# Sample memory attention of a decoder step: group order of its key turns, mixer outputs turned between its steps, and the next head's sample values made inside the state loop

## The chip, the cores and the metric

One core of one Trainium2 chip runs the whole program. The metric is device time in microseconds (us) of one execution; the time of a kernel is the median of its runs. Engines are named as in the profile: PE is TensorE (PEld its weight loads), DVE VectorE, ACT ScalarE, POOL GpSimd, SP SyncE.

## What is computed

One inference step of a two-layer decoder trunk in float32, for 512 prompt tokens and 64 sample tokens (8 sequences of 8), together 576 token columns. Layer 0 (mixer A) is: half SwiGLU, then from one input projection both an mLSTM matrix memory (4 heads of 192) and a memory cross-attention (4 heads of 64 over 256 memory rows), their outputs side by side through one projection `w_out`, then half SwiGLU. Layer 1 (mixer B) has stick-breaking attention in place of the mLSTM. The two parts that the change touches are, in short:

```
mlstm_chunk (per head, per sequence):
  w     = exp(dlog - m_t) * (q k^T)
  num   = w v + (C q) * w_inter ;  h = num / den
  C_new = decay * C + sum_s w_end[s] * v[s] k[s]^T
memory_attention (per layer; memory K/V differ per sample sequence):
  p = softmax(q k_mem^T / 8) ;  out = p v_mem
x = x + concat(o * rms_norm(h), memory_out) @ w_out
```

## The kernel before

The program is written by hand for each engine, with semaphores; each engine runs its instructions in the order in which they are written, so that order is the schedule. Large products are three float32r products of split operands (high by high, high by low, low by high), accumulated in PSUM; ACT makes a high part by a copy, DVE the low part by a subtraction. PSUM has 8 banks of 512 columns.

**State stage of layer 0** (`mla_pe`, `mla_act`, `mla_dve`), a loop over 4 heads. On PE, per head: spread a row (L1981, L1982), wait for the last head's states, q·k for five key blocks into banks 0 to 2 (L1991, one semaphore at the end), spread the sample values to 128 rows in bank 4 (L2031), turn the first pair of states (L2003), then, once DVE has made the weights `w_all` and `w_pad`, the numerators (L2037, L2042), turns of the keys (L2047, L2052), the prompt state (L2062, bank 0), and a loop over four pairs of sample sequences: numerators of the pair (L2014), turn of the next pair (L2003), updates of the pair (L2076, banks 1 and 2). DVE makes the exponents (L2151 to L2154), ACT their exponentials (L2085), then DVE makes the weighted sample value rows `wv_rows` (L2171, L2173), the weights `w_all` (L2178) and `w_pad` (L2179), copies, and one state update for each of 8 sequences (L2204), then the division (L2209 to L2213). ACT copies turned states (L2095).

**Memory attention** (`mem_attention_pe`, `_act`, `_dve`), once for each layer: four prompt blocks first; then 8 sample sequences. For sequence b PE turns its keys (L2280: four 128x128 transposes into bank b%2), ACT copies them to `kt` (L2362, two buffers), and PE makes the scores (L2291: two products of 128x32 weights by 256 columns, which land in rows 32*(b%4) of bank 2 or 4). The PE order is turn b+1, then scores b. The keys of sequences 4 to 7 are loaded by POOL (L2495) into buffers that the turns of 0 to 3 leave. Softmax is done for groups of four sequences: maxima (L2458, DVE), exponentials (L2367, ACT), division (L2461, L2462, DVE), turn of the weights (L2299, PE), copy (L2372, ACT), outputs (L2309: 8 products of 128x32 weights by 256 columns into bank 7, the four row groups following each other within each of two accumulation steps), copy (L2377), turn of the outputs (L2316). The last head's root (L2111, with a table load) stands on ACT behind the second key copy of layer 0.

**Turned mixer outputs** (`ha_pe`, `ha_act`, `ha_dve`), behind the memory attention of layer 0: for k in 0 to 5, PE turns 128 columns of `o_nat` for five token tiles (L2517) into one of three pairs of banks, ACT makes the high part (L2525), DVE the low part (L2531). PE starts it only when the memory attention's low parts are all there (`ma_out_lo`), and `w_out` only when all six low parts are there.

**w_out** (`out_pe`, L637 in `product`): four tiles of 256 output columns; a tile is 8 input chunks x 2 halves x 3 products x 2 token halves = 96 matmuls; tile 0 uses banks 0 to 3, tile 1 banks 4 to 7. While tile 0 runs, ACT and DVE split the weights of tile 1 (L609, L616); behind a tile DVE adds it to x (L1180).

## Time and profile before

| | us |
|---|---|
| three runs | 2524.32, 2514.63, 2523.37; median 2523.37 |
| the profiled execution, its own time | 2516.51 |
| its span in the profile | 2514.9 |
| granted TensorE clock, mean over the span | 0.975 of full |
| state stage of layer 0 (four heads) | about 683 to 805 |
| memory attention of layer 0 | 805.1 to 849.9 |
| turned mixer outputs | 850.0 to 858.5 |
| w_out of layer 0 begins | 858.5 |
| memory attention of layer 1, sample part | 1892.0 to 1910.5 |

Rows of the timeline give start, length, engine, line, operation, what is written from what, shapes, a count, and in brackets how long the engine had been idle before and what released it. Rows of the chain of waits give start, length, engine, what is written and the line; they follow the work that ended last. PE with no bracket had work all along. The granted clock is a share of 2.4 GHz: 0.50 is 1.2 GHz.

### The profile page before, as it was taken

The page shows a single profiled execution, that of the slowest core. Times are in us where ns is not written, and L with a number is a line of the kernel's source. Part 1 is how long each engine was busy: PE and PEld are TensorE (multiplying, and loading weights), DVE is VectorE, ACT ScalarE, POOL GpSimd, SP SyncE. Part 2 cuts the span into 40 slices and gives each one's busy share as a digit, 9 for nine tenths or more (in the row PEclk, how much of TensorE's full clock was granted, in tenths as well). Part 3 has the DMA queues.
Part 4 walks back from the last instruction along what each step waited for, and adds up shares of the span by engine and source line. Part 5 has one row for each costly group of instructions (what it writes and reads, how often), then busy time and mean ns, then how long its engine had stood idle before and what let it go on. Part 6 is the DMA issues. An engine that isn't in the chain of part 4 may idle for free.

```text
span 2514.9 us, 42099 instructions
## 1 busy us (share of the span) xinstructions
PE 2393.3 (95%) x17899; PEld 2276.0 (91%) x17899; DVE 1746.3 (69%) x2243; ACT 1009.2 (40%) x1403; POOL 114.1 (5%) x231
## 2 busy tenths in 40 slices
PE   6999999999988899999999999999999889999998
PEld 6999999999866699999999899999985569999998
DVE  6878678785257358778694588786855536877866
ACT  5434233543324444334243443342436635333422
POOL 1000000000034000000000100000101110000000
PEclk9999999999888899999999999999999989999999
DMA  5233232222224123322323132232412231322332
GB/s 185 59 110 99 60 117 68 71 65 87 62 69 121 55 68 93 93 85 74 111 85 112 63 111 75 85 100 86 143 59 80 92 109 51 110 76 85 98 87 72
DMA packets 293342, 221.95 MB, mean 88 GB/s; under 512 B 15590, under 2 KB 285166, under 8 KB 293156
## 3 DMA queue, kind: packets, MB, share of 16 engines
q1 hardware_dynamic: 283300, 186.29, 24.7%
q0 software_dynamic: 9856, 32.99, 3.9%
q8 instruction: 141, 2.31, 0.4%
q14 instruction: 45, 0.37, 0.0%
HBM read 206.78 MB, written 12.45 MB: 87 GB/s over the span
## 4 chain that ended last, share of the span: by engine, by line
PE 72%; DVE 17%; DMA 3%; issue 3%; ACT 3%; SPq 0%; POOLq 0%; POOL 0%; DVEq 0%; ACTq 0%
PE psum L1323 22%; PE psum L1259 19%; PE psum L637 11%; PE psum L662 6%; DVE wlo L1092 4%; DMA raw<-in_w_ffn_up 2%; PE psum L1245 2%; PE psum L2757 1%; PE psum L675 1%; DVE raw L1111 1%; DVE raw L1109 1%; PE psum L1991 1%; PE psum L2042 1%; DVE mixed L1428 1%; DVE hs_lo L1432 1%
## 5 line engine op out<-in xcount | busy, mean ns | idle before, releaser
L1087 ACT ACTIVATE whi<-raw 128x1024 fp32r<-128x1024 f32 (+2 forms) x424 | 409.1, 974 | 719.6 <-PE psum L1323 337.8
L1092 DVE TENSOR_TENSOR wlo<-raw,whi 128x1024 fp32r<-128x1024 f32 (+2 forms) x424 | 474.1, 1120 | 158.9 <-ACT whi L1087 158.8
L1259 PE MATMUL psum<-act_hi,whi 128*128 128x288 f32 x1040 | 306.7, 295 | 3.9 <-DVE wlo L1092 3.9
L1259 PE MATMUL psum<-act_hi,wlo 128*128 128x288 f32 x1040 | 306.1, 294 | 0.0
L1259 PE MATMUL psum<-act_lo,whi 128*128 128x288 f32 x1040 | 306.0, 294 | 0.0
L1323 PE MATMUL psum<-hs_hi,whi 128*128 128x288 f32 x1408 | 303.1, 296 | 2.4 <-DVE hs_lo L1432 2.4
L1323 PE MATMUL psum<-hs_lo,whi 128*128 128x288 f32 x1408 | 302.6, 296 | 0.0
L1323 PE MATMUL psum<-hs_hi,wlo 128*128 128x288 f32 x1408 | 302.4, 296 | 0.0
L1259 PE MATMUL psum<-bx_hi,whi 128*128 128x288 f32 x960 | 286.6, 299 | 6.6 <-DVE mixed L1425 3.8
L1259 PE MATMUL psum<-bx_lo,whi 128*128 128x288 f32 x960 | 283.9, 296 | 0.0
L1259 PE MATMUL psum<-bx_hi,wlo 128*128 128x288 f32 x960 | 283.1, 295 | 0.0
L1323 PEld LDWEIGHTS psum<-hs_hi,whi 128*128 128x128 f32 x1408 | 226.2, 189 | 4.0 <-DVE hs_lo L1432 2.4
L1323 PEld LDWEIGHTS psum<-hs_hi,wlo 128*128 128x128 f32 x1408 | 226.5, 189 | 0.0
L1323 PEld LDWEIGHTS psum<-hs_lo,whi 128*128 128x128 f32 x1408 | 226.2, 189 | 0.0
L1259 PEld LDWEIGHTS psum<-act_hi,whi 128*128 128x128 f32 x1040 | 195.0, 188 | 5.4 <-issue 5.1
L1259 PEld LDWEIGHTS psum<-act_lo,whi 128*128 128x128 f32 x1040 | 195.2, 188 | 0.0
L1259 PEld LDWEIGHTS psum<-act_hi,wlo 128*128 128x128 f32 x1040 | 195.2, 188 | 0.0
L1259 PEld LDWEIGHTS psum<-bx_hi,whi 128*128 128x128 f32 x960 | 180.6, 188 | 11.5 <-issue 5.7
L1259 PEld LDWEIGHTS psum<-bx_hi,wlo 128*128 128x128 f32 x960 | 181.4, 189 | 0.0
L1259 PEld LDWEIGHTS psum<-bx_lo,whi 128*128 128x128 f32 x960 | 181.0, 189 | 0.0
L637 PE MATMUL psum<-act_hi,whi 128*128 128x288 f32 (+2 forms) x688 | 149.8, 299 | 6.4 <-DVE act_lo L3071 2.3
L1559 DVE SCALAR_TENSOR_TENSOR work<-psum,rinv 128x576 f32<-128x576 f32 x128 | 90.9, 752 | 83.7 <-PE psum L1323 83.7
(479 smaller groups left out, 4702.4 us busy)
## 6 DMA issues: line engine op xcount, KB each, us to landing
raw<-in_w_ffn_up SPq DMA_DIRECT2D x352, 256.0 KB, 3.5
raw<-in_w_ffn_down SPq DMA_DIRECT2D x96, 384.0 KB, 3.1
raw<-in_w_ffn_down SPq DMA_DIRECT2D x32, 256.0 KB, 2.7
raw<-in_w_out SPq DMA_DIRECT2D x16, 512.0 KB, 4.3
raw<-in_w_in_a SPq DMA_DIRECT2D x14, 512.0 KB, 4.6
raw<-in_w_in_a SPq DMA_DIRECT2D x16, 384.0 KB, 3.9
raw<-in_w_kv SPq DMA_DIRECT2D x12, 512.0 KB, 4.5
vpg<-in_cache_v POOLq DMA_DIRECT2D x16, 384.0 KB, 4.0
```

The lines of the kernel that those rows point to most:

```text
L637: last = pe.matmul(psum[0:width, 4 * j + 2 * m + h, 0:HALF], w[:, k, cols], a[:, k, h * HALF:(h + 1) * HALF], start=(k == 0 and step == 0) ...
L662: last = pe.matmul(out, a[:, k, at:at + rows], w[:, k, :], start=(k == 0 and step == 0), stop=(k == KD - 1 and step == 2))
L675: last = pe.matmul(out, a[:, k, at:at + rows], w[:, k, :], start=(k == 0 and step == 0 and t % 2 == 0), stop=(k == KD - 1 and step == 2), ...
L1087: act.activation(hi_slots[W.slot[v]][:, 0:n], raw_q[quarter][:, 0:n], ACT.Copy).then_inc(S.part_hi, 1)
L1092: dve.tensor_tensor(lo_slots[W.slot[v]][:, 0:n], raw_q[quarter][:, 0:n], hi_slots[W.slot[v]][:, 0:n].bitcast(F32), ALU.subtract).then_inc( ...
L1109: dve.tensor_tensor(a21, a22, a11, ALU.subtract).then_inc(S.sums_ready, 1)
L1111: dve.tensor_tensor(a12, a12, a11, ALU.subtract).then_inc(S.sums_ready, 1)
L1245: last = pe.matmul(psum[:, 4 * m + 2 * s + h, 0:HALF], w[:, kk, s, :], a[:, k, h * HALF:(h + 1) * HALF], start=(k == 0 and step == 0), sto ...
L1259: last = pe.matmul(psum[:, bank + s, 0:HALF], w[:, k, s, :], a[name][:, k, :], start=(k == 0 and step == 0), stop=(k == QD - 1 and step == 2))
L1323: last = pe.matmul(psum[:, region_at + 2 * m + x, 0:HALF], w[:, kk, m * P:(m + 1) * P], a[:, k, x * HALF:(x + 1) * HALF], start=(k == 0 an ...
L1428: dve.tensor_tensor(mixed[:, m, 0, :], mixed[:, m, 0, :], mixed[:, m, 1, :], ALU.mult).then_inc(S.h_mixed, 1)
L1559: dve.scalar_tensor_tensor(halves(tmp[m]), psum[:, at + 2 * m:at + 2 * m + 2, 0:HALF], 0.5, halves(rinv[:, :]), ALU.mult, ALU.mult).then_i ...
```

## The change

Four edits:

1. *Sample values* (`mla_pe`, `mla_dve`). For heads 1 to 3 the spread of the sample values leaves the place behind q·k and bank 4; PE makes it in the previous head's loop over pairs, behind the updates of pair 1, in bank 0, and DVE makes `wv_rows` (now two buffers) behind its sixth of eight state updates. q·k gives a semaphore behind the second block and one at the end, and DVE waits for each before its part of `w_all`.
2. *Key turns and scores* (`mem_attention_pe`, both layers). The keys of four sequences are turned in a row, with four buffers (`kt` and the spare half of `pt`), then the scores of the four follow with the pair outside and the sequence inside, one semaphore for each group.
3. *Mixer outputs* (`ha_*`, layer 0). Their turns stand between the steps of sample group 0, over two pairs of banks in place of three, with the same places in ACT's and DVE's order; they no longer wait for `ma_out_lo`.
4. *Group 1 inside tile 0* (`out_a_first_pe`). w_out's tile 0 waits for the six mixer low parts only; the turn of group 1's weights stands behind its chunk 0, the outputs behind chunk 2, their turn behind chunk 3; `ma_out_lo` is waited for ahead of chunk 6.

```diff
@@ sb
-        wv_rows = sb("wv_rows", [P, 2, DA + 2], F32R, scope=mla_c)
+        wv_rows = sb("wv_rows", [P, 2, 2, DA + 2], F32R, scope=over)
...
@@ mla_pe
-                last.then_inc(S.qk_ready, 1)
+                    if s in (1, TT - 1):
+                        last.then_inc(S.qk_ready, 1)
+                def values(head, bank):
+                    for x in range(2):
+                        last = pe.matmul(psum[:, bank, 256 * x:256 * x + DA + 1], sel[:, x * P:(x + 1) * P], v_nat[0:NSA, 4, head, :],
+                                         start=True, stop=True)
+                    last.then_inc(S.v_spread, 1)
...
-                else:
-                    pe.wait_ge(S.h_scaled, h)
-                for x in range(2):
-                    last = pe.matmul(psum[:, 4, 256 * x:256 * x + DA + 1], sel[:, x * P:(x + 1) * P], v_nat[0:NSA, 4, h, :], start=True, stop=True)
-                last.then_inc(S.v_spread, 1)
+                    values(0, 4)
                 pe.wait_ge(S.exponents_ready, h + 1)
                 turn_states(0)
+                if h:
+                    pe.wait_ge(S.h_scaled, h)
                 pe.wait_ge(S.w_ready, h + 1)
...
+                    if p == 1 and h + 1 < HA:
+                        pe.wait_ge(S.heads_state, h + 1)
+                        values(h + 1, 0)
@@ mla_dve
+            def value_rows(head, bank):
+                dve.wait_ge(S.v_spread, head + 1)
+                rows, src = wv_rows[:, head % 2, :, 0:DA + 1], psum[:, bank, :].rearrange("p (g n) -> p g n", g=2)[:, :, 0:DA + 1]
+                step(dve.tensor_tensor(rows, src, w_rows[:, 0, :, head:head + 1].broadcast_to([P, 2, DA + 1]), ALU.mult))
+                for g in range(2):
+                    dve.scalar_tensor_tensor(rows[:, g, :], src[:, g, :], w_rows[:, 1, g, head:head + 1], rows[:, g, :], ALU.mult, ALU.subtract)
...
-                dve.wait_ge(S.qk_ready, h + 1)
-                for rows, at, to in E_SPANS[:2]:
+                for half, (rows, at, to) in enumerate(E_SPANS[:2]):
+                    dve.wait_ge(S.qk_ready, 2 * h + half + 1)
                     dve.tensor_tensor(w_all[0:rows, at:to], e_all[0:rows, at:to], flat[0:rows, at:to], ALU.mult)
...
+                    if x == 5 and h + 1 < HA:
+                        value_rows(h + 1, 0)
@@ mem_attention_pe
-            turn_keys(0)
-            pe.wait_ge(S.ms_qz, l + 1)
-            for b in range(NB):
-                if b + 1 < NB:
-                    turn_keys(b + 1)
-                pe.wait_ge(S.ms_kt, NB * l + b + 1)
+            for g in range(2):
+                for b in range(4 * g, 4 * g + 4):
+                    turn_keys(b)
+                pe.wait_ge(S.ms_qz, l + 1)
+                pe.wait_ge(S.ms_kt, NB * l + 4 * g + 4)
                 for pair in range(2):
-                    last = pe.matmul(psum[32 * (b % 4):32 * (b % 4) + 32, 2 + 2 * (b // 4), 0:M], B.qz[:, pair, b, :],
-                                     B.kt[:, b % 2, pair, :], start=(pair == 0), stop=(pair == 1))
+                    for b in range(4):
+                        last = pe.matmul(psum[32 * b:32 * b + 32, 2 + 2 * g, 0:M], B.qz[:, pair, 4 * g + b, :],
+                                         turned_keys(B, b)[:, pair, :], start=(pair == 0), stop=(pair == 1))
                 last.then_inc(S.ms_scores, 1)
...
+            if l == 0:
+                turn_weights_pe(pe, l, B, 0)
+                ha_pe(pe, 0)
+                outputs_pe(pe, l, B, 0)
+                ha_pe(pe, 1)
+                turn_outputs_pe(pe, l, B, 0)
+                for k in range(2, 6):
+                    ha_pe(pe, k)
+                return
@@ mem_attention_act
-                if b >= 2:
-                    act.wait_ge(S.ms_scores, NB * l + b - 1)
+                if b >= 4:
+                    act.wait_ge(S.ms_scores, 2 * l + 1)
...
             sample_exponents(1)
+            if l == 0:
+                states_stored(act)
+                ha_act(act, 0)
             sample_outputs(0)
+            if l == 0:
+                for k in range(1, 6):
+                    ha_act(act, k)
@@ mem_attention_dve
+            if l == 0:
+                states_stored(dve)
+                for k in range(6):
+                    ha_dve(dve, k)
             dve.wait_ge(S.ma_out_hi, 5 * l + 5)
@@ ha_pe
+        def ha_pe(pe, k):
+            pe.wait_ge(S.nat_copied, HA - 1 if k < 4 else HA)
+            if k >= 2:
+                pe.wait_ge(S.mix_lo, k - 1)
+            b = 2 * (k % 2)
...
+        def out_a_first_pe(pe):
+            w_hi, w_lo = weights(0, (KD, 256))
+            start_tile(pe, BASE_OUTA, 0)
+            pe.wait_ge(S.mix_lo, 6)
+            last = None
+            for k in range(KD):
+                if k == 6:
+                    pe.wait_ge(S.ma_out_lo, 5)
+                for m in range(2):
...
+                if k == 0:
+                    turn_weights_pe(pe, 0, MA, 1)
+                if k == 2:
+                    outputs_pe(pe, 0, MA, 1)
+                if k == 3:
+                    turn_outputs_pe(pe, 0, MA, 1)
+            last.then_inc(S.tile_done, 1)
```

## Rows read from the trace of the kernel before

**Rows 1.** The page: busy time of each engine and its share of the span.
```profile
PE 2393.3 (95%) x17899; PEld 2276.0 (91%) x17899; DVE 1746.3 (69%) x2243; ACT 1009.2 (40%) x1403; POOL 114.1 (5%) x231
```

**Rows 2.** Chain of waits, start of the third head.
```profile
750.53 4.93 PE psum L1991 x20
...
756.34 0.57 DVE wv_rows L2171
...
757.68 1.46 DVE w_all L2178 x2
```

**Rows 3.** Timelines of PE, DVE and ACT, second head's end and third's start.
```profile
745.55 0.85 PE L2014 MATMUL psum<-turned,work 96*32 96x193 f32 x8 [0.33 <-ACT turned L2095]
...
749.24 1.14 DVE L2204 SCALAR_TENSOR_TENSOR spare_wlo<-spare_wlo,work,psum 97x384 f32<-97x384 f32 x2 [0.51 <-PE psum L2076]
...
754.70 1.51 ACT L2085 ACTIVATE e_all<-e_all 128x896 f32<-128x896 f32 x3 [5.57 <-DVE e_all L2154]
```

**Rows 4.** Timelines of PE and ACT, start of the second head.
```profile
721.57 6.62 PE L1991 MATMUL psum<-qk 96*128 96x512 f32 x20 [0.19 <-DVE spare_wlo L2204]
728.12 0.92 PE L2031 MATMUL psum<-v_nat,sel 64*128 64x193 f32 x4
...
732.05 1.00 PE L2037 MATMUL psum<-v_nat,w_pad 64*128 64x193 f32 x2 [2.19 <-DVE w_pad L2179]
...
725.74 1.51 ACT L2085 ACTIVATE e_all<-e_all 128x896 f32<-128x896 f32 x3 [6.88 <-DVE e_all L2154]
```

**Rows 5.** Timeline of PE, sample part of layer 0's memory attention.
```profile
842.01 1.81 PE L2291 MATMUL psum<-ma_kt,ma_qz 128*32 128x256 f32 x8
...
844.65 1.07 PE L2309 MATMUL psum<-ma_vs,ma_pt 128*32 128x256 f32 x16 [0.47 <-ACT ma_pt L2372]
...
846.23 0.44 PE L2316 MATMUL psum<-ident,ma_kt 128*128 128x128 f32 x2
```

**Rows 6.** Timelines of ACT and DVE in the same stretch.
```profile
831.96 1.09 ACT L2362 ACTIVATE ma_kt<-psum 128x512 f32<-128x512 f32 x2 [0.20 <-PE psum L2280]
833.06 1.28 ACT L2111 ACT_TABLE_LOAD   x1
...
840.89 0.47 ACT L2367 ACTIVATE ma_e<-psum,small 128x256 f32<-128x256 f32 x1
...
838.39 0.42 DVE L2458 TENSOR_REDUCE small<-psum 128x1 f32<-128x256 f32 x1
```

**Rows 7.** Issue of the four late key loads on POOL, and all key loads' landing.
```profile
L2495 POOL DMA_DIRECT2D ma_ks<-in_cache_mem_k x4: 722/722/722, 832.2 to 836.1; - x4
...
DMA to landing us min/median/max: 2.9/3.4/5.9
```

**Rows 8.** Chain of waits, from the memory attention into w_out's first tile.
```profile
849.99 7.00 PE psum L2517 x30
...
857.01 0.66 ACT act_hi L2525
...
857.69 0.77 DVE act_lo L2531
...
858.50 6.52 PE psum L637 x36
```

**Rows 9.** Timelines of PEld (second turned chunk) and of DVE (first tile's end).
```profile
850.54 0.62 PEld L2517 LDWEIGHTS psum<-ident,o_nat 64*128 64x128 f32 x5 [0.17 <-issue]
...
873.14 1.42 DVE L1180 SCALAR_TENSOR_TENSOR x_t<-psum,x_t 128x576 f32<-128x576 f32 x2 [11.36 <-PE psum L637]
```

**Rows 10.** Windows: length, busy PE, PEld, DVE, ACT, POOL, granted clock, DMA share, GB/s.
```profile
848.00:851.00 3.00, 1.45 (x9) 1.01 (x10) 0.58 (x2) 0.74 (x4) 0.00 (x0) 1.00 0.00 0
851.00:862.00 11.00, 9.47 (x40) 7.37 (x39) 7.29 (x8) 5.63 (x7) 0.00 (x0) 0.53 0.00 0
```

**Rows 11.** Chain of waits, first key turn and last scores of layer 1.
```profile
1892.01 0.60 PE psum L2280 x4
...
1902.75 1.74 PE psum L2291 x8
```

More of the change, by code:

```diff
@@ L1032, in out_pe @@
             for t in range(4):
+                if base == BASE_OUTA and t == 0:
+                    out_a_first_pe(pe)
+                    continue
                 w_hi, w_lo = weights(t % 2, (KD, 256))
@@ L2293, in mem_attention_pe @@
                 last.then_inc(S.ms_scores, 1)
             pe.wait_ge(S.ma_out_lo, 5 * l + 4)
-            def turn_weights(g):
-                pe.wait_ge(S.ms_p, 2 * l + g + 1)
-                for m in range(2):
-                    last = pe.transpose(psum[:, 3 + 2 * g, m * P:(m + 1) * P], B.e[g][:, 0, m * P:(m + 1) * P], ident[:, :])
-                last.then_inc(S.ms_pturned, 1)
-            def outputs(g):
-                pe.wait_ge(S.ms_copied, 4 * l + 2 * g + 1)
-                if g == 0:
-                    pe.wait_ge(S.vs_loaded, 128 * (l + 1))
-                for m in range(2):
-                    for j in range(4):
-                        row = slice(32 * j, 32 * j + 32)
-                        last = pe.matmul(psum[row, 7, g * M:(g + 1) * M], B.pt[g][:, m, row], B.vs[:, 4 * g + j, m, :],
-                                         start=(m == 0), stop=(m == 1), skip_group_check=True)
-                last.then_inc(S.ms_out, 1)
@@ L2313, in turn_outputs @@
-            def turn_outputs(g):
-                pe.wait_ge(S.ms_copied, 4 * l + 2 * g + 2)
-                for c in range(2):
-                    last = pe.transpose(psum[:, 6, c * M + g * P:c * M + (g + 1) * P], B.kt[:, g, 0, c * P:(c + 1) * P], ident[:, :])
-                last.then_inc(S.ms_out, 1)
-            turn_weights(0)
-            outputs(0)
-            turn_weights(1)
-            turn_outputs(0)
-            outputs(1)
-            turn_outputs(1)
+            if l == 0:
[7 more added lines that the diff above has]
+                return
@@ new lines, in outputs_pe @@
+        def outputs_pe(pe, l, B, g):
+            pe.wait_ge(S.ms_copied, 4 * l + 2 * g + 1)
+            if g == 0:
+                pe.wait_ge(S.vs_loaded, 128 * (l + 1))
+            for m in range(2):
+                for j in range(4):
+                    row = slice(32 * j, 32 * j + 32)
+                    last = pe.matmul(psum[row, 7, g * M:(g + 1) * M], B.pt[g][:, m, row], B.vs[:, 4 * g + j, m, :],
+                                     start=(m == 0), stop=(m == 1), skip_group_check=True)
+            last.then_inc(S.ms_out, 1)
@@ L2326, in mem_attention_act, with turn_outputs_pe @@
+        def turn_outputs_pe(pe, l, B, g):
+            pe.wait_ge(S.ms_copied, 4 * l + 2 * g + 2)
+            for c in range(2):
+                last = pe.transpose(psum[:, 6, c * M + g * P:c * M + (g + 1) * P], B.kt[:, g, 0, c * P:(c + 1) * P], ident[:, :])
+            last.then_inc(S.ms_out, 1)
         def mem_attention_act(act, l, B):
@@ L2505, in mem_attention_pool @@
                 load_keys(b)
-        def ha_pe(pe):
-            pe.wait_ge(S.nat_copied, HA)
-            pe.wait_ge(S.ma_out_lo, 5)
-            for k in range(6):
-                if k >= 3:
-                    pe.wait_ge(S.mix_lo, k - 2)
-                b = 2 * (k % 3)
-                for t, at, rows in token_tiles():
-                    last = pe.transpose(psum[:, b, t * P:(t + 1) * P] if t < 4 else psum[:, b + 1, 0:NSA],
-                                        o_flat[0:rows, t, k * P:(k + 1) * P], ident[0:rows, 0:rows])
-                last.then_inc(S.mix_turned, 1)
@@ new lines, in ha_act, with ha_dve @@
+        def ha_act(act, k):
+            act.wait_ge(S.mix_turned, k + 1)
+            act.activation(act_hi[:, k, :], flat[:, 1024 * (k % 2):1024 * (k % 2) + TOK], ACT.Copy).then_inc(S.mix_hi, 1)
+        def ha_dve(dve, k):
+            dve.wait_ge(S.mix_hi, k + 1)
+            dve.tensor_tensor(act_lo[:, k, :], flat[:, 1024 * (k % 2):1024 * (k % 2) + TOK], act_hi[:, k, :].bitcast(F32),
+                              ALU.subtract).then_inc(S.mix_lo, 1)
+        def out_a_first_pe(pe):
[6 more added lines that the diff above has]
+                    pe.wait_ge(S.ma_out_lo, 5)
+                for m in range(2):
+                    cols = slice(m * P, (m + 1) * P)
+                    for step, (w, a) in enumerate(((w_hi, act_hi), (w_hi, act_lo), (w_lo, act_hi))):
+                        for h in range(2):
+                            last = pe.matmul(psum[:, 2 * m + h, 0:HALF], w[:, k, cols], a[:, k, h * HALF:(h + 1) * HALF],
+                                             start=(k == 0 and step == 0), stop=(k == KD - 1 and step == 2))
+                if k == 0:
[5 more added lines that the diff above has]
+            last.then_inc(S.tile_done, 1)
```

57 lines of the change are left out of this document (29 added, 28 removed).

## The prediction

> **What bounds the kernel now.** I read the page first: PE is busy in 95% of the span, DVE in 69%, ACT in 40% [rows 1]. So a gain has to come from the few stretches in which PE waits, or from PE work that gets shorter. The change touches three such stretches, and I read the chain of waits in each. In the state stage the chain at a head's start goes q·k on PE, value rows, `w_all` and `w_pad` on DVE, then PE again [rows 2]. In the sample part of the memory attention PE is the chain by itself: 64 turns and scores with hardly a gap, ended by the scores of the last sequences [rows 5, 11]. Behind it stands a serial tail: six turned chunks, then one last ACT copy and one last DVE subtraction, and only then w_out [rows 8]. The granted clock shows a third cost there: before 851 PE had 1.45 us of work in 3 us, and in the 11 us that followed the mean clock was 0.53, nearly all at 1.2 GHz [rows 10].
>
> **State stage, heads 1 to 3.** Moved: the value spread, four records on PE, 0.92 us [rows 4], and three DVE instructions that the chain prices at 757.68 - 756.34 = 1.34 us, 1.25 of it before the next instruction can start. No DMA moves. The new place is not free. On PE it stands between the updates of pair 1 and the numerators of pair 2, ahead of which PE idles 0.33 us [rows 3]; so 0.92 - 0.33, some 0.5 us with the overlap of neighbours, delays the updates of pair 2. On DVE it stands behind the sixth state update; DVE had finished that at 749.24 - 0.51 = 748.73 and idled 0.51 us [rows 3]. New: 748.73 + 0.5 + 1.25 = 750.4 for the seventh update in place of 749.24, so the loop, the division and the next exponents end 1.2 us later. The bound of PE's extra is 0 to 0.92.
>
> What comes back: the exponentials end at 754.70 + 1.51 = 756.2 [rows 3], and `w_all` started at 757.6, behind the value rows [rows 2]. Now it follows the exponentials: 756.2 + 1.2 = 757.4. Gain 0.2 us per head, at heads 2 and 3: the rows moved from a place where DVE was late to one where DVE is late too. q·k ends at 751.7 + 4.9 = 756.6 there and hinders nothing. At head 1 it is different: q·k takes 6.62 us in place of 4.93 [rows 2, 4] as the clock is low, and the spread behind it ended at 728.12 + 0.92 = 729.0, long after the exponentials at 727.3 [rows 4]. Now the first part of `w_all` starts at 727.3 + 1.2 = 728.5, the second at about 729.5, behind the end of q·k at 729.3; `w_pad` is done near 730.2 and PE goes on there in place of 732.05 [rows 4]. Gain 1.8 us. Sum for the stage: **2.2 us**; bounds -1.5 (nothing comes back at heads 2 and 3) to 5.5 (PE waits less, and the low-clock stretch at head 1, worth 1.7 us in q·k alone, goes too).
>
> **Key turns and scores, layer 0.** Now the eight score products of a group alternate over four row groups. The outputs (L2309) have the same form, 128x32 weights by 256 columns, and the same order, and eight of them take 1.07 us; the last two sequences' scores in the old order, four products, took 1.81 us [rows 5]. So each group's scores fall from about 3.9 to 1.1 us. PE then is no longer the chain; ACT is. Its list from 831.96 on: two copies to 833.05, the table load of 1.28 us and the root to 834.56, two copies to 835.65 [rows 6]; scores of group 0 to 836.75; two copies (they wait for those scores, as the buffers are the same) to 838.5; a table load of 1.28 to 839.8; one exponential, 0.46, to 840.3 (its maximum is there: DVE is at it from 838.39 [rows 6]); two copies to 841.4; scores of group 1 to 842.5. Before: 842.01 + 1.81 = 843.8. Gain 1.3 us only, as the table loads, hidden before behind PE, are now in the chain.
>
> **Mixer outputs.** From 842.5 on PE: turn of group 0's weights 0.44, a chunk of 0.79 (loads 0.62 and a gap of 0.17 at full clock [rows 9]), outputs 1.1, chunk 1 0.79, turn of the outputs 0.44 [rows 5], chunk 2 to 846.85. Then two bank pairs form a ring: PE 0.8, ACT 0.66, DVE 0.77 [rows 8], with hand-overs 2.27 us for two chunks. Chunk 5 is turned at 850.2, its low part there at 851.7. ACT's and DVE's group steps fit between: each has half the ring's time free. If the clock falls as before while the last chunks run, they add 0.5 us: w_out starts at 852.2 in place of 858.5, which is 6.3 us. It pays back, inside tile 0, group 1's steps: 0.44 + 1.07 + 0.44 = 1.95 us [rows 5], now PE work with nothing beside it. Their copies on ACT (0.4 each) hide behind a chunk of 12 matmuls. The final parts and then the weight split of tile 1 (ACT 1.9, DVE 2.3 us) come later than before, ending near 865.5; tile 0 ends near 869, so they stay hidden, and their cover is 3 us deep. Each of group 1's steps also changes the shape on PE from 128x128 to 128x32 and back; the hand-over from such outputs to a turn was 846.23 - 844.65 - 1.07 = 0.5 us with other work in it [rows 5], so between 0 and 0.5; I take 0.2. The layer-0 sum from keys to tile 0's end: 6.3 - 1.95 - 0.2 = **4.2 us**; bounds 1.5 (clock low from the interleaved part on) to 6.5.
>
> Against this kind of interleaving speaks a rule of the Trainium skill, TensorEngine Tiling (Array Packing), Key Properties: a change of tiling mode, not of tile, drains the TensorE. By it the order of the scores gains twice, three or four changes of mode in place of some fourteen, and group 1 inside tile 0 pays two new ones. With the rows' 0.2 us the sum is as above; with a full 0.5 us for each of the two it would be 0.8 us less.
>
> **Key turns and scores, layer 1.** The same, without the root, and with no table load ahead of the exponential. Turns from 1892.0; the fourth copy ends at 1895.0; scores to 1896.1; copies to 1898.1; exponential to 1898.6. Here a transfer can bind: POOL issues the four late loads 0.72 us apart [rows 7] as soon as the turns are done, the last at about 1895.1; with 3.4 us to landing it is there at 1898.5, the turn ends at 1899.1, the copy at 1899.7, the scores at 1900.8. Before: 1902.75 + 1.74 = 1904.5 [rows 11]. Gain **3.6 us**; bounds 1.2 (the slowest landing, 5.9 us [rows 7]) to 4.1. All behind it keeps its order and shifts along.
>
> **Sum.** 2.2 + 4.2 + 3.6 = 10.0 us. The profiled execution took 2516.51 us (span 2514.9), and less 10.0 it would be 2506.5. But that was one of the quicker ones: the three runs gave 2514.6, 2523.4 and 2524.3, and the mean of the four is 2519.7. I set the sum against this: **2509.7 us**. To the median shown, 2523.37, that is -0.54%, to the mean -0.40%. A measurement of this kernel can tell about 0.5%, 12.6 us, from no change, so this is a gain at the edge of what can be told.
>
> **Rivals.**
> *The clock stays up* (0.24). The state stage and the turned chunks get denser on PE, and the stretch before 851 that had 1.45 us of work in 3 [rows 10] is gone. Then the tail saves 858.5 - 851.7 - 1.95 = 4.85, tile 0 saves the low-clock part of its beginning (half of some 3.3 us, as the clock came back at about 861.8 in a tile begun at 858.5), and head 1 1.7 us: 2.2 + 1.7 + 4.85 + 1.6 + 3.6 = 13.9, near 2506. Against it: the ring of two leaves PE idle about a third of each chunk. The Trainium skill, TensorE: Matmul & The Clock Gate, Part 1, says that the throttled state is the default and that activity releases it; by that alone, either outcome is open.
> *The parts gain, the joints do not* (0.22). DVE's 1.2 us per head do not come back, at 3 heads, and the late keys land after 5.9 us: 0 + 3.5 + 1.2 + 1 = 5.7 us, 2514.0. For: exponentials and value spread end within 0.1 us of each other at heads 2 and 3.
> *The scores do not overlap* (0.03), so that edit 2 does not do what it says: each group still takes 3.9 us, 2.8 more; layer 1 then loses 2 us, layer 0 gains little, all in all 1 us, 2519. The form of L2309 speaks against it.
> *PE at half speed through tile 0* (0.04), the slower side. Sparse turns, then a tile interrupted three times: if the clock is low from 845 on and does not come back before tile 0's end, the tile, 873.14 - 858.5 = 14.6 us [rows 8, 9] with 1.6 of it low-clock loss, takes 26 + 3.9, begins at 853.5 and ends at 883.4, 10.3 later than before. With 5.8 gained elsewhere that is +4.5, 2524. It turns the sign once PE does work worth 10 us at full clock at 1.2 GHz beyond what it did so before. Before, 3.3 us of the stream were enough for the clock to return.
> *Forecast as summed*: 0.47.
>
> **Chances and range.** Faster by over 0.5%: most of the first rival, the upper edge of the forecast, and some of the noise between runs: 0.33. Within 0.5%: 0.63. Slower: 0.04. The range goes from 13.9 us gained with 5 us for a quick set of runs, 2501, to 5.7 gained with 5 us for a slow one, 2519.
>
> **What would show it.** State loop: a DVE gap of none ahead of the seventh update, and L2037 some 0.2 us sooner after q·k's start at heads 2 and 3, nearly 2 at head 1. Sample part: two score groups of 1.1 us, PE waiting for ACT between turns, group 1's scores ending about 1.3 us sooner in layer 0 and 3.6 in layer 1 after the first turn. Tail: chunks 1.1 us apart, w_out 6.3 us sooner, tile 0 two microseconds longer. It is wrong if a turn waits for `ma_ks` by DMA for more than 1 us, if tile 1 waits for its weights, or if the clock line shows fewer or more low stretches between 720 and 865.

## The result and the profile after

The changed kernel took **2514.97 us** (median of 18 runs, 2504.03 to 2523.86) against 2521.49 (18 runs, 2509.97 to 2534.49): ratio 0.9971, 95% interval 0.9957 to 0.9985. In a second comparison, with other chip time, it was 2514.17 against 2524.98, ratio 0.9954 (0.9939 to 0.9969). Over all runs of the study the mean of before is 2524.0 (109 runs) and of after 2514.4 (28 runs): 9.6 us gained, in both comparisons within 0.5%. The two profiled executions don't show it: 2516.51 us before and 2516.4 after, spans 2514.9 and 2514.2. Why is one question of what follows; which of the four edits gained it is the other.

The page after, busy time of each engine, against [rows 1]:

```profile
PE 2390.9 (95%) x17899; PEld 2274.9 (90%) x17899; DVE 1744.8 (69%) x2243; ACT 1008.9 (40%) x1403; POOL 113.3 (5%) x231
```

The same work, 2.4 us less of PE. So the gain is waiting that went, or clock.

Line numbers have moved. In the changed kernel q·k is L1996, the numerators of `w_pad` L2048 (before L2037), the prompt state L2073 (L2062), key turns L2306, their copies L2397, scores L2317, turn of the weights L2341, outputs L2351, turned chunks L2559, w_out's tile 0 L2585.

**State stage.** Chain of waits of the changed kernel, start of the third head, against [rows 2]:

```profile
748.56 6.62 PE psum L1996 x20
...
755.75 0.87 ACT turned L2109 x2
756.62 0.61 ACT e_all L1855 x2
...
757.25 1.28 ACT L2125
...
758.54 0.31 ACT small L2125
...
759.10 1.17 DVE h_nat L2147
...
761.48 1.16 DVE o_nat L2149
762.64 0.88 DVE k_nat L2208
...
763.57 2.84 PE psum L2073 x16
```

The value rows and `w_all` are gone from the chain. In their place stands something that the prediction had not named: table load and root of the last head (L2125) on ACT, its three norm instructions on DVE (two of them shown), and the copy of the turned keys that PE needs for the prompt state, all in series. The timeline of PE shows both joints of that head:

```profile
748.56 6.62 PE L1996 MATMUL psum<-qk 96*128 96x512 f32 x20 [0.83 <-DVE spare_wlo L2222]
756.10 0.56 PE L2048 MATMUL psum<-v_nat,w_pad 64*128 64x193 f32 x2
763.57 2.84 PE L2073 MATMUL psum<-k_nat,wv 128*97 128x192 f32 x16 [0.85 <-DVE k_nat L2208]
```

The same head in the timeline of before:

```profile
759.31 0.95 PE L2037 MATMUL psum<-v_nat,w_pad 64*128 64x193 f32 x2 [2.20 <-DVE w_pad L2179]
```

L2048 starts 7.54 us after q·k's start with no wait; before it was 8.78 with 2.20 of idle (759.31 - 750.53), though q·k was 1.7 us longer here. At L2073 PE idles 0.85 us, which it did not before.

**Keys, scores, tail of layer 0.** Timeline of PE; each group's eight score products begin within the rows of L2317, against [rows 5, 8]:

```profile
825.50 1.09 PE L2306 MATMUL psum<-ident,ma_ks 128*128 128x128 f32 x8
826.93 1.12 PE L2306 MATMUL psum<-ident,ma_ks 128*128 128x128 f32 x8 [0.34 <-ACT ma_kt L2397]
830.00 0.41 PE L2317 MATMUL psum<-ma_kt,ma_qz 128*32 128x256 f32 x2 [1.95 <-ACT spare_whi L2397]
...
831.00 1.09 PE L2306 MATMUL psum<-ident,ma_ks 128*128 128x128 f32 x8
...
835.78 0.64 PE L2317 MATMUL psum<-ma_kt,ma_qz 128*32 128x256 f32 x2 [2.23 <-ACT spare_whi L2397]
...
837.64 0.69 PE L2341 MATMUL psum<-ident,ma_e 128*128 128x128 f32 x2
...
845.21 0.83 PE L2559 MATMUL psum<-ident,o_nat 128*128 128x128 f32 x5 [0.62 <-DVE act_lo L2569]
847.66 0.50 PE L2585 MATMUL psum<-act_hi,whi 128*128 128x288 f32 x2 [1.62 <-DVE act_lo L2569]
...
852.47 0.42 PE L2585 MATMUL psum<-act_hi,wlo 128*128 128x288 f32 x2
852.82 1.07 PE L2351 MATMUL psum<-ma_vs,spare_whi 128*32 128x256 f32 x16
853.82 0.53 PE L2585 MATMUL psum<-act_hi,whi 128*128 128x288 f32 x2
```

From 830.00 to the next turn at 831.00 the first group's scores take 1.0 us; the second group's take 1.9, because they fall into a low stretch of the clock (granted 0.50 from 835.78 to 837.64; 0.64 for a row in place of 0.41). PE waits for ACT ahead of both. w_out begins at 847.66.

**Layer 1.** Chain of waits, sample part, against [rows 11]:

```profile
1890.05 3.97 DMA ma_ks<-in_cache_mem_k
1894.02 0.04 issue
1894.07 0.67 PE psum L2306 x4
1894.74 0.02 issue
1894.76 0.61 ACT spare_whi L2397
1895.37 0.14 issue
1895.50 1.07 PE psum L2317 x16
1896.57 0.38 PE psum L2341 x2
```

The late keys are the chain now, as the prediction said: issue, 3.97 us of transfer, turn, copy, scores. The timeline of PE has its waits for them:

```profile
1893.18 0.65 PE L2306 MATMUL psum<-ident,ma_ks 128*128 128x128 f32 x4 [0.51 <-DMA ma_ks<-in_cache_mem_k]
1894.07 0.66 PE L2306 MATMUL psum<-ident,ma_ks 128*128 128x128 f32 x4 [0.24 <-DMA ma_ks<-in_cache_mem_k]
```

**Where the profiled executions hide the gain.** Windows of the changed kernel over three stages: state stage, from the turn of group 0's weights to tile 0's end, and, last, from the turn of group 0's weights in layer 1 through the stick-breaking attention to the first tile of its output projection. Columns are those of [rows 10].

```profile
681.62:801.72 120.10, 108.23 (x652) 76.42 (x652) 75.75 (x152) 33.42 (x64) 39.16 (x69) 0.86 0.28 80
837.64:862.40 24.76, 21.73 (x173) 18.71 (x170) 9.05 (x15) 8.36 (x15) 0.00 (x0) 0.97 0.02 5
1896.50:2061.33 164.83, 140.50 (x1019) 93.45 (x1016) 83.30 (x164) 84.91 (x148) 22.26 (x41) 0.83 0.28 94
```

The same last stretch in the trace of before:

```profile
1904.42:2060.53 156.11, 131.39 (x1016) 88.20 (x1015) 83.34 (x163) 84.79 (x148) 22.25 (x41) 0.89 0.29 100
```

It is 8.7 us longer after, PE's busy time grew by 9.1 us for the same matmuls, and the clock fell from 0.89 to 0.83. The change touches only its first few microseconds. Either the change lowers the clock there, or it is chance.

### The profile page after: what moved, and what is told of

Read it like the earlier page. It is cut to its first block, busy times and chain, and to the rows that moved or that the text cites. A ratio compares the mean times of both kernels' runs of the same rounds, so it can differ in the third digit from the quotient of the medians.

```text
span 2514.2 us, 42103 instructions
## 1 busy us (share of the span) xinstructions
PE 2390.9 (95%) x17899; PEld 2274.9 (90%) x17899; DVE 1744.8 (69%) x2243; ACT 1008.9 (40%) x1403; POOL 113.3 (5%) x231
## 3 DMA queue, kind: packets, MB, share of 16 engines
q1 hardware_dynamic: 283300, 186.29, 24.8%
## 4 chain that ended last, share of the span: by engine, by line
PE 70%; DVE 19%; ACT 4%; issue 3%; DMA 3%; SPq 0%; POOL 0%; DVEq 0%; ACTq 0%
PE psum L1328 22%; PE psum L1264 20%; PE psum L639 10%; PE psum L664 6%; DVE wlo L1097 4%; DMA raw<-in_w_ffn_up 2%; PE psum L2816 1%; PE psum L1996 1%; PE psum L677 1%; PE psum L1250 1%; DVE raw L1116 1%; DVE raw L1114 1%; DVE mixed L1433 1%; DVE hs_lo L1437 1%; DVE raw L1111 1%
## 5 line engine op out<-in xcount | busy, mean ns | idle before, releaser
L1264 PEld LDWEIGHTS psum<-bx_hi,whi 128*128 128x128 f32 x960 | 180.0, 187 | 12.5 <-issue 7.2
L639 PE MATMUL psum<-act_hi,whi 128*128 128x288 f32 (+2 forms) x656 | 142.1, 298 | 4.9 <-DVE act_lo L3130 2.3
```

The costliest lines, as they stand in the source:

```text
L639: last = pe.matmul(psum[0:width, 4 * j + 2 * m + h, 0:HALF], w[:, k, cols], a[:, k, h * HALF:(h + 1) * HALF], start=(k == 0 and step == 0) ...
L1264: last = pe.matmul(psum[:, bank + s, 0:HALF], w[:, k, s, :], a[name][:, k, :], start=(k == 0 and step == 0), stop=(k == QD - 1 and step == 2))
```

## The experiments

A number used throughout: the time at the low level, 1.2 GHz, in a stretch is 2 x (1 - granted clock) x its length, as the clock has two levels. The executions of one kernel differ mostly by it: over the 227 timed runs that have a clock, within each kernel, 0.001 more of mean clock goes with 1.6 us less time (0.7 to 2.0 by kernel), and the mean clock of one kernel scatters by about 0.0025, so 4 us. I therefore give, beside the ratio, the mean **brought to one clock**, mean time + 1.6 us x (mean clock - 0.972) / 0.001, with its standard error. For the three sets of before that gives 2524.2, 2524.2 and 2524.0 (0.6), and for the two of after 2513.6 (0.6) and 2514.3 (1.0): 10.3 us. It has a limit: it takes off whatever an edit itself does to the clock, as if that were scatter. What an edit is worth in time is the mean as measured, and a table below has both. The expectations from the second group of runs on took off more, half of the low-level time (2.5 us for 0.001); their sizes for single edits, such as 5.6 for edit 2, are by that measure.

### The parts alone

All start from the changed kernel. Edit 1 alone undoes the rest. Undoing edit 2 restores the order on PE, but not its four buffers and its one semaphore for each group; the key turns and scores then take 12.7 to 13.2 us in the traces where before has 12.5 to 12.9.

```diff
+            if l in (0, 1):
+                turn_keys(0)
+                pe.wait_ge(S.ms_qz, l + 1)
+                for b in range(NB):
+                    if b + 1 < NB:
+                        turn_keys(b + 1)
...
-            for g in range(2):
+            for g in range(0 if l in (0, 1) else 2):
...
-            if l == 0:
-                turn_weights_pe(pe, l, B, 0)
-                ha_pe(pe, 0)
...
             mem_attention_pe(pe, 0, MA)
+            for k in range(6):
+                ha_pe(pe, k)
+            pe.wait_ge(S.mix_lo, 6)
```

> Edit 1 alone (sample values in the state loop, two semaphores for q.k). Theory A, from the profile after: the state stage is 1.7 us shorter, the rest unchanged, median 1 to 2.5 us below before; a new idle of about 0.9 us stands ahead of the prompt state at heads 1 to 3, as ACT's table load and root are late. Rival B: the stage gains nothing (within 0.5 us), the 1.7 us were the clock's; then median within 1 us of before. Stage from the end of the memory attention of layer 1 to w_out (unchanged): about 135 us as before under both, if its clock has to do with the new scores; 135 or 143 by chance if not.

Measured: 2519.08 against 2524.98, ratio 0.9986 (0.9972 to 1.0001); to one clock 2520.4 (0.9), a gain of **3.8**.

Edit 2 alone has edits 3 and 4 undone as above and edit 1 so, with one semaphore behind q·k again:

```diff
+                values(h, 4)
                 pe.wait_ge(S.exponents_ready, h + 1)
...
-                    if p == 1 and h + 1 < HA:
-                        pe.wait_ge(S.heads_state, h + 1)
-                        values(h + 1, 0)
...
+                value_rows(h, 4)
                 dve.wait_ge(S.exp_ready, h + 1)
```

> Edit 2 alone (keys of four turned in a row, scores of four row groups alternating), both layers. Theory A: sample part of layer 1, first key turn to first turn of the weights, 9.6 us in place of 12.5; layer 0 about 11.2 in place of 12.5; median 4 us below before, less whatever the clock takes. If thinner scores let the clock fall ahead of the stick-breaking stage (theory C), that unchanged stage shows 143 us in place of 135 and the median is at or above before. Rival D: its clock is chance; then the mean clock of the runs is the same as before's and the median is 3 to 5 us lower.

Measured: 2529.38, ratio 1.0018 (1.0001 to 1.0036), slower as it stands. But its mean clock is 0.9680, the lowest of all kernels; to one clock 2522.2 (1.0), a gain of **2.0**. Windows of its trace, key turns of layer 0 and then up to tile 0's end:

```profile
828.40:842.82 14.42, 9.91 (x67) 6.14 (x65) 5.09 (x9) 8.14 (x14) 2.88 (x4) 0.74 0.25 74
842.82:874.81 31.99, 28.11 (x173) 22.16 (x170) 9.05 (x14) 8.23 (x15) 0.00 (x0) 0.72 0.10 33
```

The key turns, 12.5 us at full clock before, take 14.4 at 0.74: the new order leaves PE waiting for ACT, and in this trace the clock went with it. 7.6 us at the low level there and 18.1 in the tail eat what the order gives. The key turns are no single case: two of the kernels below that have all four edits show the same in layer 0, this one with a split wait undone:

```profile
826.59:840.71 14.12, 9.94 (x66) 6.57 (x65) 5.10 (x9) 8.15 (x14) 2.89 (x4) 0.74 0.25 75
```

Over all traces that stage takes 12.1 to 12.2 us three times and 14.1, 14.3 and 14.4 with the new order, and 12.5 to 13.2 with the old one. So in layer 0 edit 2 gains nothing on the average; it loses 0.4. That the tail's low stretch comes with it is one trace; that edit 2 without edit 1 lowers the mean clock is likely from its 12 runs and 12 more below (0.9693), not shown.

Edits 3 and 4 alone have edits 1 and 2 undone, by the two diffs above.

> Edits 3 and 4 alone (mixer outputs between the steps, group 1 inside tile 0), old order of keys and scores. Theory A: from the first turn of the weights to the end of w_out's tile 0 some 5 us less than before's 29.4 us (24.5), of which about 4.8 by the earlier start and the rest by the clock being up in tile 0; median 4 to 5 us below before. Rival: what edit 3 gains is only the clock, then the stretch is 2 us shorter when tile 0 begins at 1.2 GHz. Unchanged stick-breaking stage 135 us under theory C, 135 or 143 by chance under D.

Measured: 2528.04, ratio 1.0004 (0.9988 to 1.0020); to one clock 2523.5 (1.0), a gain of **0.7**.

The whole change again, beside these:

> The changed kernel once more. Theory C: the unchanged stage between layer 1's memory attention and its w_out takes about 143 us again, clock 0.83, and the mean clock of the runs is about 0.971 as in the 18 runs, below that of before. Theory D: the stage takes 135 about as often as 143. Median 6 to 8 us below before under both, since that is what 18 runs gave.

Measured: ratio 0.9954, as given above. The parts add to 6.5 (standard error about 2) to one clock, the whole gives 10.3 (0.8).

### The whole without one part

Edit 1 undone in the changed kernel (the diff above):

> The changed kernel without edit 1 (sample values where they were; edits 2, 3 and 4 in). If the parts add up at equal clock (5.6 for edit 2, 2.1 for edits 3 and 4), the mean time with the low-clock loss taken off is 7.7 us below before's 2453.2, and the median depends on the clock: 5 to 8 us below before if edits 3 and 4 cure edit 2's clock loss, no more than 1 us below if they don't.

Measured: 2523.54 against 2525.57, ratio 0.9991 (0.9969 to 1.0013), so without edit 1 the other three gain nothing that the runs can tell; to one clock 2520.3 (1.0), and edit 1 is worth 6.4 there. The mean clock of its runs is 0.9693, so nothing shows that edits 3 and 4 cure what edit 2 seems to do to it.

Edit 2 undone in the changed kernel:

> The changed kernel without edit 2 (old order of keys and scores in both layers; edits 1, 3 and 4 in). At equal clock 3.2 + 2.1 = 5.3 us below before; mean clock as before's. Median 3 to 6 us below before; first key turn to the turn of the weights 12.5 us in both layers again.

Measured: 2516.21, ratio 0.9975 (0.9954 to 0.9995); to one clock 2519.5 (1.1). Edit 2 is worth 5.6 there, against 2.0 alone. So to one clock edits 1 and 2 are each worth more in the whole than alone, by 2.6 and 3.6 us with an error of about 2: at the edge of what these runs can tell.

All together, the gain in the mean against before of the same set, with its standard error, and the gain to one clock:

| edits | mean as measured | mean clock | to one clock |
|---|---|---|---|
| 1 | 4.7 (1.5) | 0.9723 | 3.8 |
| 2 | -3.8 (1.8) | 0.9680 | 2.0 |
| 3, 4 | -1.4 (1.8) | 0.9703 | 0.7 |
| 2, 3, 4 | 0.9 (2.2) | 0.9693 | 3.9 |
| 1, 3, 4 | 8.1 (1.8) | 0.9733 | 4.6 |
| all, two sets | 5.9 (2.0), 10.9 (1.2) | 0.9713, 0.9723 | 10.6, 9.9 |

The three sets of before that have a clock are at 0.9711 to 0.9724. As measured, the kernels with edit 1 are faster in the mean by three errors or so, and none without it is (edit 1 alone has an interval of the ratio that just reaches 1).

Edit 2 in layer 1 only, with edits 1, 3 and 4 undone:

```diff
+            if l in (0,):
+                turn_keys(0)
...
-            for g in range(2):
+            for g in range(0 if l in (0,) else 2):
```

> Edit 2 in layer 1 alone, everything else as before. If the 2 x 9.5 us of extra low clock of edit 2 alone came with the thinner scores ahead of the stick-breaking stage, this kernel has them too (mean clock 0.968) and is no faster than before. If they came in layer 0 (there the old serial tail follows thin work, 18 us of low clock), the mean clock is before's 0.9717 and the median is 3 us lower than before's: sample part of layer 1 at 9.5 us in place of 12.5, as a load wait of 0.75 us stays.

Measured: 2526.71, ratio 0.9991 (0.9971 to 1.001); to one clock 2523.5 (1.1), a gain of 0.7. Its trace has the stage itself at 9.4 us in place of 12.5, 3.1 shorter. A stage gain of 3 of which 0.7 (1.2) arrives: where the rest goes could not be shown, as the stage behind differs by 10 us between traces of one kernel (below).

### Chance or cause in the clock

Two looks at the kernel before, unchanged:

> The kernel before, looked at again. If the quick stick-breaking stage of the one trace of before (156 us from the turn of the weights to the first tile of w_out, 34 us of it at low clock) was chance, this trace has about 162 us there with 48 at low clock, as seven traces of other kernels have; its state stage lies anywhere between 118 and 133 us. If the earlier value belongs to the kernel, it is 156 again.

> The kernel before, a third look: same as for the second. Under chance, the state stage of the two looks differs by several us, following its low-clock time at half a us per us.

Measured: 2527.33 us (span 2525.7, clock 0.971) and 2538.64 us (2537.0, 0.965). Windows of the second, state stage and the last stretch:

```profile
685.13:815.34 130.21, 115.60 (x652) 82.49 (x653) 76.09 (x152) 33.77 (x64) 39.12 (x69) 0.81 0.26 74
1916.28:2082.41 166.13, 141.05 (x1016) 92.35 (x1016) 83.34 (x163) 84.96 (x148) 22.26 (x41) 0.84 0.28 94
```

So the long stretch does not need the change: the unchanged kernel has 156.1, 155.5 and 166.1 us in it. In all 14 traces it lies between 155.5 and 166.1, with 34 to 55 us at the low level. **Chance is the likely account** of the 8.7 us: the trace of before was a quick draw. It is not shown, as both traces near 156 are of the unchanged kernel, and all eleven others, with whichever edits, have 161.5 to 165.0; a short stretch that the edited kernels have less often would look the same.

The state stage is another matter. Lengths in all traces, with the low-level time worked out as above, one kernel after the other as named on the left:

```
                                       state stage, us (of it at 1.2 GHz)
values behind q·k (before, two looks,  121.8 (32) 133.7 (59) 130.2 (48) 118.9 (26)
 edit 2, edits 3+4, edit 2 in layer 1, 133.2 (58) 125.1 (39) 118.5 (25)
 edit 1 undone)                        mean 125.9 (41)
values in the loop (after, again,      120.1 (35) 117.8 (29) 118.5 (30) 119.1 (30)
 edit 1, edit 2 undone; then the three 119.6 (27) 118.1 (34) 117.6 (36)
 below, in their order)
                                       mean 118.7 (32)
```

Edit 1 shortens the stage by 7.2 us (standard error 2.5) in the mean of these. Brought to the same low-level time, half a microsecond for each, it is 2.5 to 3; the rest is that the old order falls into long low stretches in some executions, and the new one did in none of seven. By heads 1 to 3 together: 83.5, 91.6 and 92.1 us in the three traces of before, 78.1 to 81.4 in all seven with edit 1. A quick head takes 27.3 us in the old order with q·k at 4.93, a slow one 30.6 or more with q·k at 8.2 to 8.3. In the new order q·k is never quick: 6.62 us or more at each of the 21 heads, and yet no head is over 28.4 us. Why the clock goes so differently in the two orders is not shown. What such a stretch does, in the chain of waits of the second look, start of the third head:

```profile
753.96 8.32 PE psum L1991 x20
762.28 0.86 PE psum L2031 x4
763.14 0.02 issue
763.16 0.57 DVE wv_rows L2171
...
764.50 1.46 DVE w_all L2178 x2
...
766.14 0.59 PE psum L2037 x2
```

q·k takes 8.32 us in place of 4.93, and spread, rows and weights follow it in series: 12.2 us to L2037, with 2.20 of PE idle. From q·k's end it is 3.9 us, as in the quick head (8.78 - 4.93). The new order in the first trace of after had q·k at 7.71 us at its second head, and L2048 came 8.57 us behind its start:

```profile
720.70 7.71 PE L1996 MATMUL psum<-qk 96*128 96x512 f32 x20 [0.69 <-DVE spare_wlo L2222]
...
729.27 0.56 PE L2048 MATMUL psum<-v_nat,w_pad 64*128 64x193 f32 x2
```

From q·k's end it is 0.9 us. So at a slow q·k the new order saves 3 us, against 1.2 of delay that it brings to each head.

### What of edit 1 does it, and what is left

Is it the semaphore in the middle of q·k, or the moved values?

```diff
-                    dve.wait_ge(S.qk_ready, 2 * h + half + 1)
+                    dve.wait_ge(S.qk_ready, 2 * h + 2)
```

> The changed kernel, with VectorE waiting for the whole q.k ahead of the first part of the weights, as before the change. Theory: with the value spread out of the chain, PE's q.k at low clock (6.6 to 7.8 us) still ends 0.9 to 2 us after VectorE could begin, and the split wait hides most of it; without it the state stage is 1.5 to 4 us longer (119 to 124 us) and the median 1.5 to 4 us above the changed kernel's 2514.5. Rival: the split is worth nothing (within 1 us), as the first part waits for the exponentials anyway.

Measured: 2514.74 against 2523.62, ratio 0.9969 (0.9949 to 0.9989), the mean of 2514.4 that the changed kernel has too; to one clock 2515.9 (1.2), 2.1 (1.3) above the changed kernel. So the moved values are the bulk of the gain, and what the split wait is worth, 0 to 2 us, these runs can't tell. Its trace has the wait at the third head:

```profile
749.26 6.62 PE L1996 MATMUL psum<-qk 96*128 96x512 f32 x20 [0.84 <-DVE spare_wlo L2222]
757.81 0.56 PE L2048 MATMUL psum<-v_nat,w_pad 64*128 64x193 f32 x2 [1.11 <-DVE w_pad L2197]
```

L2048 comes 8.55 us behind q·k's start in place of 7.54, and half of that comes back at L2073, where PE idles 0.33 in place of 0.85.

Does the new wait at L2073 cost anything? The square of the last head goes ahead of ACT's exponentials, the root right behind them, and DVE sums the squares while it waits for ACT:

```diff
+                if h:
+                    head_square_act(act, h - 1)
                 act.wait_ge(S.exponents_ready, h + 1)
...
                 ins.then_inc(S.exp_ready, 1)
                 if h:
-                    head_square_act(act, h - 1)
+                    head_root_act(act, h - 1)
...
+                else:
+                    head_squares_dve(dve, h - 1)
                 dve.wait_ge(S.exp_ready, h + 1)
```

> The changed kernel with the earlier square, sum and root in the state stage alone (sample part as in the changed kernel). PE's idle ahead of the prompt state (2.9 us over three heads in the changed kernel) is gone. If it gains what it takes away, the median is 2.5 to 3 us below the changed kernel's 2514.5; if the time only goes into q.k at low clock (8.2 us in the version with both edits, in place of 6.6), it is within 1 us.

Measured: 2515.02, ratio 0.9975 (0.9957 to 0.9994); to one clock 2513.4 (1.0). The wait is gone in the trace (L2073 follows the turns with no idle), and of the 2.9 us that it had at three heads 0.4 (1.1) arrives. In that trace q·k takes 7.82 to 8.32 us at heads 1 to 3, in place of 6.62 to 7.81: the rival of the expectation, that the time goes into q·k at low clock.

The same, and all eight key copies of ACT in a row with the exponentials of group 0 behind them and the root behind the fourth:

```diff
-            for b in range(6):
+            for b in range(NB):
                 copy_keys(b)
-                if l == 0 and b == 1:
+                if l == 0 and b == 3:
                     head_root_act(act, HA - 1)
             sample_exponents(0)
-            for b in range(6, NB):
-                copy_keys(b)
```

> The changed kernel, with ScalarE's last head's square ahead of its exponentials, the root behind them and VectorE's sum of squares in its wait for them (heads 1 to 3), and in the sample part the root behind the fourth key copy and group 0's exponential behind the eighth. Theory: the new idle of PE ahead of the prompt state (1.14, 0.85 and 0.91 us at the three heads) was the table load and root being late: it goes, 2.5 to 3 us. In layer 0 scores of group 0 start 1.6 us sooner, the turn of the weights 1.5 to 2.5 us sooner. Sum 4 to 5.5 us below the changed kernel at equal clock. Rival: another wait takes its place (VectorE ahead of the first state updates), then under 1.5 us.

Measured: 2512.31, ratio 0.9953 (0.9935 to 0.9970); to one clock 2512.1 (1.0), 1.7 (1.1) below the changed kernel: nothing that can be told apart. The key turns and scores of layer 0 took 10.8 us in its trace in place of 12.1, with no low stretch, of which the changed kernel has 2.1 us. So part of the 1.4 is clock, and part the table load that no longer stands ahead of the first scores. In its chain of waits the late keys stand there instead, and a table load ahead of the exponential:

```profile
829.01 3.71 DMA ma_ks<-in_cache_mem_k
...
834.08 1.28 ACT L2404
```

What that gained is under the scatter of the whole.

## Why the prediction was right or wrong

**The total** came out: within 0.5%, by 0.29% in the first comparison, and 2514.97 lies in the range. The sum of 10.0 us stands against 9.6 over all runs and 10.3 brought to one clock. That is partly luck, as the terms are not where the gain is. The prediction gave edit 1 2.2 us and the other three 7.8. As measured, the other three without edit 1 gain 0.9 (2.2), edit 1 alone gains 4.7 (1.5), and taking edit 1 away costs nearly the whole gain. Brought to one clock the other three are worth 3.9, still half of the forecast. The predicted time missed the median by 5.3 us; 4.3 of it is the base, four executions with a mean of 2519.7 where 109 have 2524.0.

**State stage: the step that failed.** "The rows moved from a place where DVE was late to one where DVE is late too", 2.2 us in all, bounds to 5.5. At the same low-level time the traces give 2.5 to 3; edit 1 alone gives 3.8 to one clock, and 4.7 as measured. Two things were wrong. The working put q·k at heads 2 and 3 of the changed kernel at 4.9 us, where it "hinders nothing"; it took 6.62 us or more at every head of every trace with edit 1, and L2048 starts 0.9 us behind its end. And the profile shown was one draw: I took the low stretch at head 1 as the place for it. In the looks that followed the low level reached q·k at other heads too, and there the old order pays spread, rows and weights behind an 8.32 us q·k. The average gain of the stage in the traces is 7.2 (2.5), not 2.2, beyond the bound of 5.5. The checks named came out in part: no gap of DVE ahead of the seventh update, L2048 1.9 us sooner at head 1 (8.57 against 10.48 us behind q·k's start). Two were off: at head 2 it was 1.2 sooner and not 0.2 (by the prediction's own sum the loop ends 1.2 later and `w_all` comes 0.2 sooner, so the check should have said 1.4), and PE waits 0.85 us at L2073. That wait is the one that took the old one's place; I had costed DVE's delay of 1.2 us per head without asking who is next behind the norm. It turned out to cost nothing that the runs can tell.

**Keys and scores.** The order does what the form of L2309 promised: a group of scores in 1.07 us in place of about 3.9. So the rival "the scores do not overlap" is out. Layer 1: 12.5 to 9.6 us, 2.9 gained of 3.6, two turns waiting 0.51 and 0.24 us for `ma_ks`, both under the 1 us that I set as the mark. Layer 0: 12.5 to 12.1, 0.4 gained of 1.3, the missing 0.8 being the second group's scores at 1.2 GHz; in three of six traces with this order the low level reached further and the stage took 14.1 to 14.4. So the layer-1 part of the term holds in every trace (9.4 to 9.6 against 12.5 to 12.7), the layer-0 part does not.

**Tail of layer 0.** From the turn of group 0's weights to tile 0's end the old order took 26.0 us with no low clock, 27.3 with 3.4 at the low level and 29.4 with 10.2; the new one 24.2 with none (edit 2 undone) and 24.8 with 1.3; the second trace of after has 26.2 with 4.6. So at full clock it gains 1.8, and against the trace of before 4.6; the forecast of 4.2 less 1.3 for the keys, 2.9, lies between. From the first key turn to tile 0's end, the stretch of that 4.2, the three traces of before take 41.9, 39.8 and 40.3 us and the two of after 36.9 and 38.4: 5.0 gained against the trace shown, 3.0 in the means. w_out begins 22.2 us behind the first key turn in place of 27.2, so 5.1 sooner and not 6.3, and the chunks of the ring came 1.0 to 1.5 us apart, not 1.1. The sign of being wrong that named the clock line did show: at the low level are 3.4 us of that stretch in place of 10.2, and 16.2 at heads 1 to 3 in place of 13.7. The rival "the clock stays up" has its clock in the tail (a granted mean of 0.97 over the window), but not its 13.9 us. Group 1's steps inside tile 0 cost 1.5 us and not 2.15: outputs at 852.82, w_out back at 853.82, 1.35 us after the product before them in place of 0.27, so 1.1; each turn 0.2. The outputs themselves take some 0.87 of the 1.1 (four steps 0.22 apart, as the rows of L2317 show for this form), which leaves 0.2 us for the two changes of shape, as the prediction took it. The Trainium skill, TensorEngine Tiling (Array Packing), Key Properties, says that a change of tiling mode, not of tile, drains the TensorE; the trace agrees with a drain of some 0.1 us for each change, not 0.5. Tile 1 does not wait for its weights: ACT's part starts at 856.51, DVE's ends at 860.8, and the tile at 862.4. The cover is 1.6 us, half of the 3 I gave it.

**PE at half speed through tile 0**: no trace of the changed kernel shows it. Edit 2 alone comes near (18.1 us at 1.2 GHz in a tail of 32.0) and is slower in real time. In the eight traces that have edits 3 and 4 the tail has at most 4.6 us at the low level; the key turns ahead of it still have 7.3 and 7.4 in two of them.

**What stays open.** (1) Which share each edit has: the stage gains add to 7.6 to 15.1 us (state 2.5 to 7.2, keys 0.4, tail 1.8 to 4.6, layer 1 2.9), the whole is 10. (2) The unchanged stretch between tile 0's end and layer 1's memory attention, 994 to 999 us, is 2.4 us longer in traces with edit 4, with a scatter of 1.1; and the prompt blocks ahead of layer 0's key turns, which no edit touches, took 25.8 to 26.3 us in the three traces of before and 23.7 and 23.8 in the two of after, with 10 to 14 us and 6.5 at the low level. No term of the prediction has either. (3) Whether the edits help each other, 3.8 (2.1) to one clock. (4) What sets the clock in the state stage, and so how much of edit 1's gain is its shorter chain and how much the clock.

## What to carry to other kernels

Before you price a change from one trace, look at the same stage in two or three executions of the unchanged kernel: what is serial behind an operation that the clock can stretch costs most in executions that your trace does not show. Move such work to where it does not follow that operation, and ask of each delay that you accept who is next behind it. Give a part's gain as measured and at the same granted clock: the first is what the edit is worth, clock and all; the second has less scatter, but it hides what the edit does to the clock.

## What the runs showed of the hardware

- The granted clock of one unchanged kernel ranged so that its state stage had 32, 59 and 48 us at 1.2 GHz in three executions and took 121.8, 133.7 and 130.2 us. The Trainium skill, TensorE: Matmul & The Clock Gate, Part 1, says that the count of slow matmuls varies from run to run of the same kernel; the traces agree. It also puts the penalty of the ramp below 1% of a typical span. Here the low level comes back in many stretches: about 143 us of a run of 2524.7 lie at 1.2 GHz (mean clock 0.9717). At 1.6 us for 0.001 that is 45 us, 1.8%, an estimate that stretches the slope to a full clock that no run had.
- The low level was granted also while PE had work all along: the second group's scores, 835.78 to 837.64, at 0.50, behind 2.23 us of idle. In the last stretch PE was busy 140.50 of 164.83 us at a mean clock of 0.83.
- Eight products of 128x32 weights over four row groups took 1.07 us where the four last ones in the old order, group by group, took 1.81 [rows 5]; the two changes of shape around such a group inside a dense stream of 128x128 cost some 0.2 us together.
- 0.001 of mean clock went with 1.6 us of run time. The 5.0 us at the low level that 0.001 stands for would cost half, 2.5, if PE set the pace all along. The difference, about a third, seems to lie where PE waits or another engine sets the pace; that is argued, not shown.
